# A hybrid decoder layer on eight cores: the first weights as one transfer of whole rows, activations in groups of one, three and four, and three dummy products behind six memsets

## Chip, cores and metric

The kernel runs on all 8 cores of one Trainium2 chip, with the same program on each core. The metric is the device time of the slowest core in microseconds (us). Each of a core's engines has its own instruction stream: TensorE (PE, with its weight loads shown as PEld), VectorE (DVE), ScalarE (ACT), GpSimd (POOL) and SyncE (SP, which here only issues transfers and waits).

## What is computed

One layer of a decoder in float32: RMS norm, a projection to pooling inputs, queries, keys, values and gates, a multi-scale causal pooling branch beside a sliding-window attention branch with sinks, both gated and summed, an output projection, and a gated feed-forward part with a short convolution.

```python
h = rmsnorm(x, g_mix)
z = h @ w_in
u, q, k, v, gl = jnp.split(z, SPLITS, axis=-1)
a = pool_mix(u, pool_prefix, pos0, w_pool_grp, pool_scale)
o, k_state, v_state = attend(q, k, v, sinks)
ga, gb = jnp.split(jax.nn.sigmoid(gl), N_BRANCHES, axis=-1)
mixed = ga * (a @ w_branch_pool) + gb * (o @ w_branch_attn)
x = x + mixed @ w_out
f, conv_state = conv_ffn(x, conv_prefix, g_ffn, w_up, conv_w, conv_b, w_down)
x = x + f
```

D_MODEL is 1024, D_FF 2816, the prompt has 1024 tokens; there are 8 further sequences of 8 new tokens each. The end is `rmsnorm(x, g_final)`.

## The kernel before, in words

Each core takes 128 prompt tokens, one sampled sequence (8 tokens), 2 halo tokens, and 128 earlier tokens for keys and values: 266 columns (`COLS`), of which 138 (`OWN`) go through the whole layer. The activations `xT` lie as 8 row groups of 128 channels (`KD = 8`), each 128 partitions x 266 columns. All weights stream from HBM as pairs of units of 1 MB (`weights[i]`, 128 partitions x 2048 floats, 16 tiles of 128 x 128) into a ring of 11 slots (`RING`). SP issues them in the order of use and refills a slot once PE has finished its two units (`units_done`).

Pair 0 holds the tiles of keys and values, turned so that tiles 2n and 2n + 1 belong to row group n. SP issues it in four quarters of 4 tiles, alternating with four parts of `xT` of two row groups each (L268 to L270). Then come pairs 1 and 2, the tables, the caches, pairs 3 and 4, and so on (L271 to L287). Pair 1 holds q0 and q1, pair 2 q2 and q3, pair 3 u0 and u1.

At the start DVE sets `ones` and `eps`, PE runs `WARM = 8` dummy products on `ones` (L339), and then the first real products: for each of the 8 row groups one product for the keys (L345) and one for the values (L348), each with 266 columns. A product in float32 is two passes in the trace, so a count of 2 there is one product. Before row group n PE waits for `xg_done` (DVE has multiplied this row group by the gain, L591) and for the quarter of the weights. DVE waits for the gain vector `vec` (issued on ACT's queue, L494) and the part of `xT`. ACT squares `xT` two row groups at a time (L498) and DVE sums the squares into one row group (L597, L598), which a product with `ones` (L360) sums over channels; behind it ACT and DVE form the inverse root `inv`, with which DVE scales each projection as it reads it out.

Behind the keys and values PE runs q0, the sum product, q1 to q3 (L329, 138 columns), three transposes, u0 and so on. POOL clears `qx` (L776), and has nothing more to do until the values have been read out; it writes `hn`, the normed activations for the gates, at L787. The first reader of the late part of `vec` is DVE's step on the scores behind L636.

Of the kernel before, what the change touches and what calls it, by code (L numbers as in the profile page):

```python
# [14 lines left out]
KD = D // P  # L15
# [61 lines left out]
AUX = 3  # L77
SCORES = 4

WARM = 8  # L80

Y_PARTS = [slice(0, 3), slice(3, 6), slice(6, KD)]
Y_STORES = [slice(0, 384), slice(384, 768), slice(768, KD * OWN)]
# [16 lines left out]
V_CONV = V_PSCALE + NG  # L100
V_SINK = V_CONV + 4 * 2 * NFF
V_SINKX = V_SINK + NKV * NQ
N_VEC = V_SINKX + 1
# [9 lines left out]
class Chain:  # L113
# [5 lines left out]
    def link(self, instruction):  # L119
        instruction.then_inc(self.done, 1)  # L120
        self.count += 1
        self.engine.wait_ge(self.done, self.count)


def hybrid_layer(nc, x, weights, vectors, tables, pool_w, pool_state, conv_state, cache_k, cache_v,
                 y_out, u_out, k_out, v_out, cache_k_out, cache_v_out, tail_out):
    with ExitStack() as ctx:
# [64 lines left out]
        def sem(name):  # L192
            return ctx.enter_context(nc.semaphore(name))


        x_in = [sem(f"x_in{n}") for n in range(4)]
        w_first = [sem(f"w_first{n}") for n in range(4)]
        w_in = [sem(f"w_in{n}") for n in range(RING)]
        vec_in, ident_in, table_in = sem("vec_in"), sem("ident_in"), sem("table_in")
        cache_in, pool_in, conv_in = sem("cache_in"), sem("pool_in"), sem("conv_in")  # L200
        stored, y_stored = sem("stored"), sem("y_stored")

# [23 lines left out]
                                                        sem("d_done"))  # L226
        sq_summed, prefix_done, tails_done = sem("sq_summed"), sem("prefix_done"), sem("tails_done")
        pool_step = sem("pool_step")

        block = ctx.enter_context(nc.Block())  # L230

# [32 lines left out]
        @block.sync  # L264
        def _(sp):

            first = weights[0].rearrange("p (t c) -> p t c", c=P)
            for n in range(4):  # L268
                sp.dma_start(xT[:, 2 * n:2 * n + 2, :], x[:, 2 * n:2 * n + 2, :]).then_inc(x_in[n], 16)  # L269
                sp.dma_start(ring[:, 0, 4 * n:4 * n + 4, :], first[:, 4 * n:4 * n + 4, :]).then_inc(w_first[n], 16)  # L270
            for i in range(1, PAIRS):  # L271
                if i >= RING:

                    sp.wait_ge(units_done, 2 * (i - RING) + 2)
                sp.dma_start(ring[:, i % RING, :, :], weights[i].rearrange("p (t c) -> p t c", c=P))\
                    .then_inc(w_in[i % RING], 16)

                if i == 2:
                    sp.dma_start(ident[:, :], tables[:, T_IDENT:T_MASK]).then_inc(ident_in, 16)
                    sp.dma_start(table[:, T_MASK:N_TABLE], tables[:, T_MASK:N_TABLE]).then_inc(table_in, 16)  # L280
                    sp.dma_start(ckT[:, :], cache_k).then_inc(cache_in, 16)
                    sp.dma_start(cv[:, :], cache_v).then_inc(cache_in, 16)
                elif i == 4:
                    sp.dma_start(pstate[:, :, :], pool_state).then_inc(pool_in, 16)
                    sp.dma_start(wgrp[:, :, :], pool_w).then_inc(pool_in, 16)
                elif i == RING:
                    sp.dma_start(cstate[:, :, :, :], conv_state).then_inc(conv_in, 16)  # L287

            for n in (0, 2):
                sp.wait_ge(scaled, n + 1)  # L290
                sp.dma_start(y_rows[:, Y_STORES[n]], yg_rows[:, Y_STORES[n]]).then_inc(y_stored, 16)
            sp.wait_ge(y_stored, 16 * len(Y_PARTS))
            sp.wait_ge(stored, 16 * 6)

        @block.tensor
        def _(pe):
            def weight(tile_no):

                pair, n = divmod(tile_no, 16)
                if pair == 0:  # L300
                    if n % 4 == 0:
                        pe.wait_ge(w_first[n // 4], 16)
                elif n == 0:
                    pe.wait_ge(w_in[pair % RING], landed(2 * pair))
                return ring[:, pair % RING, n, :]
# [29 lines left out]


            pe.wait_ge(ones_done, 1)
            for n in range(WARM):
                pe.matmul(PS[:, SCORES, 0:P], ones[:, :], ones[:, :], start=True, stop=True)  # L339

# [150 lines left out]

        @block.scalar
        def _(a):
            a.dma_start(vec[:, :], vectors).then_inc(vec_in, 16)  # L494
            for n in range(4):
                rows = slice(2 * n, 2 * n + 2)
                a.wait_ge(x_in[n], 16)
                a.activation(sqx[:, rows, :], xT[:, rows, :], ACT.Square).then_inc(x_sq, 1)  # L498

            def rough_inverse_root(n, cols):  # L500

                a.wait_ge(ssq_full, n)
                a.activation(rough[:, cols], PS[:, AUX, cols], ACT.Abs_reciprocal_sqrt, bias=eps[:, :], scale=1.0 / D)\
                    .then_inc(rough_done, 1)


            a.wait_ge(ones_done, 2)
            a.activation(unread[:, :], eps[:, :], ACT.Abs_reciprocal_sqrt)
            rough_inverse_root(1, slice(0, COLS))


            a.wait_ge(xmax_done, 1)
            a.activation(xprob[:, :], xprob[:, :], ACT.Exp, bias=xstat[:, 1:2], accum_out=xstat[:, 2:3])
            a.activation(xstat[:, 3:4], xstat[:, 3:4], ACT.Exp).then_inc(xexp_done, 1)
            for v in range(NKV):
                a.wait_ge(max_done, v + 1)
                heads = slice(v * NQ, (v + 1) * NQ)
                for c in range(NQ):
                    h = v * NQ + c
                    a.activation(prob[:, v, c, :], prob[:, v, c, :], ACT.Exp, bias=minus[:, h:h + 1],  # L520
                                 accum_out=psum[:, h:h + 1])
                a.activation(esink[:, heads], esink[:, heads], ACT.Exp).then_inc(exp_done, 1)

            for n in range(2 * KD):
                a.wait_ge(units_done, U_GATE + n + 1)
                a.activation(gates[:, n // KD, n % KD, :], acc(f"gate{n}")[:, 0:OWN], ACT.Sigmoid)\  # L526
                    .then_inc(free["act"], 1)


            for m in range(KD):  # L530
                wait_read(a, f"out{m}")
                gain = vec[:, V_GFFN + m:V_GFFN + m + 1]
                a.activation(h2g[:, m, :], x2[:, m, :], ACT.Copy, scale=gain).then_inc(h2g_done, 1)  # L533
            rough_inverse_root(2, slice(0, OWN))

            def last_tap(j):

                wait_read(a, f"up{j}")
                if j >= 2:

                    a.wait_ge(act_done, j - 1)
                for val in range(2):
                    a.activation(conv[:, j % 2, val, :], ext[:, j, val, CSTATE:EXT], ACT.Identity,  # L543
                                 bias=conv_vec[:, 3, val, j:j + 1], scale=conv_vec[:, 2, val, j:j + 1]).then_inc(tap_done, 1)

            def silu(j):
                a.wait_ge(taps_done, 2 * j + 1)
                a.activation(conv[:, j % 2, 0, :], conv[:, j % 2, 0, :], ACT.Silu).then_inc(silu_done, 1)

            for j in range(NFF):  # L550
                last_tap(j)
                if j >= 1:
                    silu(j - 1)
            silu(NFF - 1)


            a.activation(unread[:, :], eps[:, :], ACT.Abs_reciprocal_sqrt)
            for m in range(KD):
                a.wait_ge(y_added, m + 1)
                if m == KD - 1:  # L560
                    a.wait_ge(sq_summed, 2 * KD - 2)
                    a.activation(sq[:, m % 2, :], y2[:, m, :], ACT.Square).then_inc(last_sq, 1)
                a.activation(yg[:, m, :], y2[:, m, :], ACT.Copy, scale=vec[:, V_GFIN + m:V_GFIN + m + 1]).then_inc(yg_done, 1)  # L563
            rough_inverse_root(3, slice(0, OWN))
            a.wait_ge(scaled, 2)
            a.dma_start(y_rows[:, Y_STORES[1]], yg_rows[:, Y_STORES[1]]).then_inc(y_stored, 16)

        @block.vector
        def _(dve):
# [14 lines left out]

            dve.memset(ones[:, :], 1.0).then_inc(ones_done, 1)
            dve.memset(eps[:, :], EPS).then_inc(ones_done, 1)
            dve.wait_ge(vec_in, 16)
            for k in range(KD):
                if k % 2 == 0:
                    dve.wait_ge(x_in[k // 2], 16)  # L590
                dve.tensor_scalar(xg[:, k, :], xT[:, k, :], vec[:, V_GMIX + k:V_GMIX + k + 1], None, ALU.mult)\  # L591
                    .then_inc(xg_done, 1)
                if k >= 3 and k % 2:

                    n = k // 2
                    dve.wait_ge(x_sq, n + 1)
                    link(dve.tensor_tensor(sqx[:, 0:2, :], sqx[:, 0:2, :], sqx[:, 2 * n:2 * n + 2, :], ALU.add))  # L597
# [36 lines left out]


            dve.wait_ge(table_in, 16)  # L636

            def mask_scores(v):
                dve.wait_ge(scores_full, 1)
# [133 lines left out]
        def _(pool):  # L773
            chain = Chain(pool, pool_step)
            link = chain.link
            link(pool.memset(qx[:, :], 0.0))  # L776


            wait_read(pool, "v")
# [29 lines left out]
            for g, w in enumerate(WINDOWS):  # L809
                h = w // 2  # L810
                first = w - 1
# [187 lines left out]
```

## Time and profile before

| What | Value |
|---|---|
| Median of 3 runs | 240.59 us (239.25 to 242.6) |
| The profiled execution's own time | 240.13 us |
| Its span, on the slowest core (core 6) | 238.3 us |
| Spans of the eight cores | 235.5 to 238.3 us |
| PE busy | 224.4 us, 94% |
| DVE, ACT, POOL busy | 88.4, 56.0, 30.8 us |
| Moved by DMA | 60.34 MB, mean 253 GB/s |

The page of the profile describes one execution on its slowest core. Busy shares are of the span, and the chain is followed back from the last instruction to whatever released each step. All times of single instructions are counted from the start of the span. The views by core differ only in the first 30 us, so the rows below come mostly from there and from several cores.

### The profile page before, as it was taken

To read this page: it belongs to the slowest core of one execution; us is meant where nothing else is said; L and a number is where in the kernel's file an instruction comes from. 1 tells how busy PE (TensorE), PEld (TensorE's weight loads), DVE (VectorE), ACT (ScalarE), POOL (GpSimd) and SP (SyncE) were. 2 spreads that over 40 slices of the span, in tenths; PEclk is the share of its full clock that TensorE was granted. 3 is DMA by queue.
4 is the path that set the end of the run, shared out by engine and by line. 5 is a ranking of instruction groups with operands and counts; after the bars stand their busy time and mean duration, and the time that the engine had idled before them with its cause. 6 is when DMAs were issued, how large, how long until landed. Compare 5 with 4: busy or idle time off the path is not lost.

```text
span 238.3 us, 4400 instructions; the slowest of 8 cores (235.5 to 238.3 us)
## 1 busy us (share of the span) xinstructions
PE 224.4 (94%) x1818; PEld 218.7 (92%) x1818; DVE 88.4 (37%) x304; ACT 56.0 (23%) x136; POOL 30.8 (13%) x74
## 2 busy tenths in 40 slices
PE   6667999999999999999999999999999999999990
PEld 5556989999979999999999999999999999999980
DVE  1420639905120343112464554646556461000013
ACT  3230203710001000223542332424233251000010
POOL 0000540781000000442000000000000022111110
PEclk9799999999999999999999999999999999999996
DMA  6999999999999999999999999988988870000002
GB/s 128 245 307 322 311 269 299 331 321 308 332 337 318 326 337 345 330 340 330 329 329 340 322 340 298 297 285 272 309 250 285 269 268 0 3 0 3 0 0 95
DMA packets 10675, 60.34 MB, mean 253 GB/s; under 512 B 1504, under 2 KB 2416, under 8 KB 3872
## 3 DMA queue, kind: packets, MB, share of 16 engines
q1 hardware_dynamic: 10080, 58.92, 77.6%
q0 software_dynamic: 288, 0.84, 0.9%
q8 instruction: 14, 0.23, 0.4%
q10 hardware_dynamic: 288, 0.31, 0.4%
q14 instruction: 5, 0.04, 0.1%
HBM read 58.66 MB, written 1.40 MB: 252 GB/s over the span
## 4 chain that ended last, share of the span: by engine, by line
PE 84%; DMA 6%; DVE 3%; ACT 3%; SPq 2%; issue 0%; DVEq 0%
PE PS L329 63%; PE PS L482 17%; DMA ring<-weights 6%; ACT prob L520 2%; SPq L270 1%; PE PS L378 1%; PE PS L432 1%; PE PS L405 1%; SPq L269 1%; ACT L526 1%; DVE big L647 0%; DVE prob L640 0%; DVE yg L768 0%; PE PS L417 0%; PE PS L490 0%
## 5 line engine op out<-in xcount | busy, mean ns | idle before, releaser
L329 PE MATMUL PS<-h2g,ring 128*128 128x138 f32 x704 | 83.4, 280 | 0.0
L329 PEld LDWEIGHTS PS<-h2g,ring 128*128 128x128 f32 x704 | 83.2, 189 | 0.0
L482 PE MATMUL PS<-act,ring 128*128 128x136 f32 x352 | 40.9, 279 | 0.0
L482 PEld LDWEIGHTS PS<-act,ring 128*128 128x128 f32 x352 | 40.8, 190 | 0.0
L543 ACT ACTIVATE conv<-ext,vec 128x138 f32<-128x138 f32 x44 | 19.7, 495 | 52.1 <-DVE ext L725 52.1
L329 PEld LDWEIGHTS PS<-hn,ring 128*128 128x128 f32 x256 | 30.6, 189 | 1.3 <-issue 0.8
L329 PE MATMUL PS<-hn,ring 128*128 128x138 f32 x256 | 31.5, 281 | 0.2 <-ACT gates L526 0.2
L737 DVE SCALAR_TENSOR_TENSOR conv<-ext,vec,conv 128x138 f32<-128x138 f32 x88 | 27.8, 358 | 0.8
L329 PE MATMUL PS<-xg,ring 128*128 128x138 f32 (+1 forms) x128 | 17.0, 288 | 1.6 <-DMA ring<-weights 1.6
L724 DVE TENSOR_TENSOR ext<-PS,inv 128x138 f32<-128x138 f32 x22 | 6.6, 302 | 32.0 <-PE PS L329 32.0
L329 PEld LDWEIGHTS PS<-xg,ring 128*128 128x128 f32 x128 | 16.2, 189 | 2.5 <-DMA ring<-weights 2.1
L329 PE MATMUL PS<-mixed,ring 128*128 128x138 f32 x128 | 15.3, 280 | 0.0
L329 PEld LDWEIGHTS PS<-mixed,ring 128*128 128x128 f32 x128 | 15.2, 189 | 0.0
L762 DVE TENSOR_TENSOR y<-PS,x 128x8 f32<-128x8 f32 x8 | 1.3, 167 | 34.3 <-PE PS L482 34.3
L849 POOL COPY tails<-ext 128x44 f32<-128x44 f32 x2 | 0.5, 266 | 82.2 <-DVE ext L725 82.2
L526 ACT ACTIVATE gates<-PS 128x138 f32<-128x138 f32 x16 | 4.4, 286 | 27.3 <-PE PS L329 27.2
L345 PE MATMUL PS<-xg,ring 128*128 128x266 f32 x16 | 5.9, 458 | 4.8 <-DMA ring<-weights 4.8
L712 DVE TENSOR_TENSOR branch<-PS,gates 128x276 f32<-128x276 f32 x8 | 3.6, 446 | 17.9 <-PE PS L329 17.9
L563 ACT ACTIVATE yg<-y,vec 128x138 f32<-128x138 f32 x8 | 3.3, 408 | 28.6 <-DVE y L763 28.6
L533 ACT ACTIVATE h2g<-x,vec 128x138 f32<-128x138 f32 x8 | 3.3, 410 | 27.4 <-DVE x L719 27.4
L345 PEld LDWEIGHTS PS<-xg,ring 128*128 128x128 f32 x16 | 3.4, 222 | 6.2 <-issue 5.5
L329 PE MATMUL PS<-aT,ring 128*128 128x138 f32 x64 | 8.8, 280 | 0.0
(136 smaller groups left out, 177.7 us busy)
## 6 DMA issues: line engine op xcount, KB each, us to landing
ring<-weights SPq DMA_DIRECT2D x53, 1024.0 KB, 17.8
xT<-x SPq DMA_DIRECT2D x4, 266.0 KB, 7.1
ring<-weights SPq DMA_DIRECT2D x4, 256.0 KB, 7.8
u<-uext POOLq DMA_DIRECT2D x1, 336.0 KB, 8.5
table<-tables SPq DMA_DIRECT2D x1, 297.0 KB, 15.8
wgrp<-pool_w SPq DMA_DIRECT2D x1, 256.0 KB, 18.2
y<-yg SPq DMA_DIRECT2D x1, 192.0 KB, 1.9
y<-yg ACTq DMA_DIRECT2D x1, 192.0 KB, 2.2
```

The costliest lines, as they stand in the source:

```text
L269: sp.dma_start(xT[:, 2 * n:2 * n + 2, :], x[:, 2 * n:2 * n + 2, :]).then_inc(x_in[n], 16)
L329: ins = pe.matmul(out, w, row(n), start=n == 0, stop=n == count - 1)
L345: ins = pe.matmul(keys, weight(2 * n), xg[:, n, :], start=first, stop=last)
L482: ins = pe.matmul(acc(f"down{m}")[:, 0:TOKENS], w, act[:, k, :], start=k == 0, stop=k == NFF - 1)
L520: a.activation(prob[:, v, c, :], prob[:, v, c, :], ACT.Exp, bias=minus[:, h:h + 1], accum_out=psum[:, h:h + 1])
L526: a.activation(gates[:, n // KD, n % KD, :], acc(f"gate{n}")[:, 0:OWN], ACT.Sigmoid)\
L533: a.activation(h2g[:, m, :], x2[:, m, :], ACT.Copy, scale=gain).then_inc(h2g_done, 1)
L543: a.activation(conv[:, j % 2, val, :], ext[:, j, val, CSTATE:EXT], ACT.Identity, bias=conv_vec[:, 3, val, j:j + 1], scale=conv_vec[:, 2, v ...
L563: a.activation(yg[:, m, :], y2[:, m, :], ACT.Copy, scale=vec[:, V_GFIN + m:V_GFIN + m + 1]).then_inc(yg_done, 1)
L712: dve.tensor_tensor(branch[:, m % 2, :, :], acc(f"branch{m}")[:, 0:2 * OWN].rearrange("p (a n) -> p a n", a=2), gates[:, :, m, :], ALU.mul ...
L724: dve.tensor_tensor(ext[:, j, 0, CSTATE:EXT], acc(f"up{j}")[:, 0:OWN], inv[:, 0:OWN], ALU.mult)
L737: ins = dve.scalar_tensor_tensor(rows, ext[:, j, val, tap:tap + OWN], conv_vec[:, tap, val, j:j + 1], rows, ALU.mult, ALU.add)
```

## The change

The four alternating pieces of `xT` and of pair 0 are replaced. SP now issues row group 0 of `xT`, then the whole pair 0 in one transfer of full rows (128 rows of 8 KB), then row groups 1 to 3, then 4 to 7. PE waits once for pair 0. ACT fetches only the first 28 columns of `vec` (all gains); the other 185 columns go on SP's queue behind the table, and DVE waits for them before it reads scores. The dummy products are three in place of eight, and wait until POOL has cleared `hn` six times, each time behind the end of the last.

```diff
-WARM = 8
+TICKS, WARM = 6, 3
+
+X_PARTS = [slice(0, 1), slice(1, 4), slice(4, KD)]
...
-            for n in range(4):
-                sp.dma_start(xT[:, 2 * n:2 * n + 2, :], x[:, 2 * n:2 * n + 2, :]).then_inc(x_in[n], 16)
-                sp.dma_start(ring[:, 0, 4 * n:4 * n + 4, :], first[:, 4 * n:4 * n + 4, :]).then_inc(w_first[n], 16)
+            for n, part in enumerate(X_PARTS):
+                sp.dma_start(xT[:, part, :], x[:, part, :]).then_inc(x_in[n], 16)
+                if n == 0:
+                    sp.dma_start(ring[:, 0, :, :], first).then_inc(w_first, 16)
...
                     sp.dma_start(table[:, T_MASK:N_TABLE], tables[:, T_MASK:N_TABLE]).then_inc(table_in, 16)
+                    sp.dma_start(vec[:, V_CONV:N_VEC], vectors[:, V_CONV:N_VEC]).then_inc(vec_in, 16)
...
-                    if n % 4 == 0:
-                        pe.wait_ge(w_first[n // 4], 16)
+                    if n == 0:
+                        pe.wait_ge(w_first, 16)
...
             pe.wait_ge(ones_done, 1)
+            pe.wait_ge(paced, TICKS)
             for n in range(WARM):
...
-            a.dma_start(vec[:, :], vectors).then_inc(vec_in, 16)
+            a.dma_start(vec[:, 0:V_CONV], vectors[:, 0:V_CONV]).then_inc(gain_in, 16)
             for n in range(4):
                 rows = slice(2 * n, 2 * n + 2)
-                a.wait_ge(x_in[n], 16)
+                for i, part in enumerate(X_PARTS):
+                    if part.start <= rows.stop - 1 < part.stop:
+                        a.wait_ge(x_in[i], 16)
...
-            dve.wait_ge(vec_in, 16)
+            dve.wait_ge(gain_in, 16)
             for k in range(KD):
-                if k % 2 == 0:
-                    dve.wait_ge(x_in[k // 2], 16)
+                for i, part in enumerate(X_PARTS):
+                    if k == part.start:
+                        dve.wait_ge(x_in[i], 16)
...
             dve.wait_ge(table_in, 16)
+            dve.wait_ge(vec_in, 16)
...
             link(pool.memset(qx[:, :], 0.0))
+            for n in range(TICKS):
+                pool.memset(hn[:, :, :], 0.0).then_inc(paced, 1)
+                pool.wait_ge(paced, n + 1)
```

On SP's queue, at the start of the program, these transfers stand in a row before. The names are destination and source, the shape is partitions x floats.

```order
1 L269 DMA xT<-x 128x532
2 L270 DMA ring<-weights 128x512
3 L269 DMA xT<-x 128x532
4 L270 DMA ring<-weights 128x512
5 L269 DMA xT<-x 128x532
6 L270 DMA ring<-weights 128x512
7 L269 DMA xT<-x 128x532
8 L270 DMA ring<-weights 128x512
9 L275 DMA ring<-weights 128x2048 x2
10 L279 DMA ident<-tables 128x128
11 L280 DMA table<-tables 128x594
12 L281 DMA ckT<-cache_k 128x128
```

And with the change, up to the same transfer of the cache:

```order
1 L272 DMA xT<-x 128x266
2 L274 DMA ring<-weights 128x2048
3 L272 DMA xT<-x 128x798
4 L272 DMA xT<-x 128x1064
5 L279 DMA ring<-weights 128x2048 x2
6 L283 DMA ident<-tables 128x128
7 L284 DMA table<-tables 128x594
8 L285 DMA vec<-vectors 128x185
9 L286 DMA ckT<-cache_k 128x128
```

Eight transfers became four, the whole of pair 0 moved ahead of row groups 1 to 7, and the late part of `vec` came in ahead of the cache.

On PE, from the dummy products to the second row group, the program has before:

```order
1 L339 MATMUL PS<-ones 128x128 [waits ones_done]
2 L339 MATMUL PS<-ones 128x128 x7
3 L345 MATMUL PS<-xg,ring 128x266 [waits w_first0,xg_done]
4 L348 MATMUL PS<-xg,ring 128x266
5 L345 MATMUL PS<-xg,ring 128x266 [waits xg_done]
6 L348 MATMUL PS<-xg,ring 128x266
7 L345 MATMUL PS<-xg,ring 128x266 [waits w_first1,xg_done]
```

With the change it has:

```order
1 L345 MATMUL PS<-ones 128x128 [waits paced,ones_done]
2 L345 MATMUL PS<-ones 128x128 x2
3 L351 MATMUL PS<-xg,ring 128x266 [waits w_first,xg_done]
4 L354 MATMUL PS<-xg,ring 128x266
5 L351 MATMUL PS<-xg,ring 128x266 [waits xg_done]
6 L354 MATMUL PS<-xg,ring 128x266
7 L351 MATMUL PS<-xg,ring 128x266 [waits xg_done]
```

The first dummy now waits for POOL too, five dummies are gone, and the waits for quarters 1 to 3 are gone while the first one covers all of pair 0.

## Rows read from the trace of the kernel before

**Rows 1.** The page, the chain that ended last, by line:

```profile
PE PS L329 63%; PE PS L482 17%; DMA ring<-weights 6%; ACT prob L520 2%; SPq L270 1%; PE PS L378 1%; PE PS L432 1%; PE PS L405 1%; SPq L269 1%; ACT L526 1%; DVE big L647 0%; DVE prob L640 0%; DVE yg L768 0%; PE PS L417 0%; PE PS L490 0%
```

**Rows 2.** Spans by core, core 7:

```profile
core 7: 235.8 us, clock 0.987
```

**Rows 3.** Timeline of PE, core 6: start, us, what, [idle before]:

```profile
1.06 3.78 PE L339 MATMUL PS<-ones 128*128 128x128 f32 x16 [1.06 <-DVE eps L586]
7.79 0.69 PE L345 MATMUL PS<-xg,ring 128*128 128x266 f32 x2 [2.94 <-DMA ring<-weights]
...
20.66 2.15 PE L329 MATMUL PS<-xg,ring 128*128 128x138 f32 x16 [1.64 <-DMA ring<-weights]
...
29.07 1.21 PE L329 MATMUL PS<-xg,ring 128*128 128x153 f32 x8
```

**Rows 4.** Timeline of PE, core 2, keys and values, then q0:

```profile
6.77 1.23 PE L345 MATMUL PS<-xg,ring 128*128 128x266 f32 x2 [1.93 <-DMA ring<-weights]
...
11.21 1.23 PE L345 MATMUL PS<-xg,ring 128*128 128x266 f32 x2 [0.55 <-DMA ring<-weights]
...
16.51 0.61 PE L345 MATMUL PS<-xg,ring 128*128 128x266 f32 x2
...
19.20 2.04 PE L329 MATMUL PS<-xg,ring 128*128 128x138 f32 x16
```

**Rows 5.** Timeline of PE, core 7, keys and values, then u0:

```profile
8.32 1.22 PE L345 MATMUL PS<-xg,ring 128*128 128x266 f32 x2 [3.65 <-DMA ring<-weights]
...
11.61 0.61 PE L345 MATMUL PS<-xg,ring 128*128 128x266 f32 x2
...
26.74 2.32 PE L329 MATMUL PS<-xg,ring 128*128 128x153 f32 x16 [0.70 <-DMA ring<-weights]
```

**Rows 6.** Timeline of PE, core 3, keys and values:

```profile
8.91 1.23 PE L345 MATMUL PS<-xg,ring 128*128 128x266 f32 x2 [4.07 <-DMA ring<-weights]
...
15.11 0.61 PE L348 MATMUL PS<-xg,ring 128*128 128x266 f32 x2
```

**Rows 7.** Stretches of core 6: busy us, then granted clock, DMA share, GB/s:

```profile
0.00:5.00 5.00, 3.78 (x16) 3.49 (x16) 0.17 (x2) 1.53 (x2) 0.41 (x5) 1.00 0.59 126
5.00:10.00 5.00, 2.21 (x7) 1.81 (x8) 1.97 (x5) 1.05 (x2) 0.00 (x0) 0.88 0.92 213
10.00:15.00 5.00, 5.00 (x18) 3.77 (x16) 2.40 (x6) 1.79 (x3) 0.00 (x0) 0.78 1.03 308
```

**Rows 8.** The same view of core 2:

```profile
0.00:5.00 5.00, 3.78 (x16) 3.49 (x16) 0.80 (x4) 1.93 (x2) 0.41 (x5) 1.00 0.52 117
5.00:10.00 5.00, 3.23 (x7) 2.52 (x8) 1.34 (x3) 0.65 (x1) 0.00 (x0) 1.00 0.92 138
```

**Rows 9.** Line L270, core 6, the last quarter of pair 0:

```profile
L270 SPq DMA_DIRECT2D ring<-weights x1: 782/782/782, 4.3 to 4.3; - x1
...
DMA to landing us min/median/max: 12.5/12.5/12.5
```

**Rows 10.** Line L275, core 6, pair 3:

```profile
L275 SPq DMA_DIRECT2D ring<-weights x1: 707/707/707, 12.5 to 12.5; - x1
...
DMA to landing us min/median/max: 16.0/16.0/16.0
```

**Rows 11.** Groups of POOL by form, core 6: count, busy us, mean ns:

```profile
L787 POOL TENSOR_TENSOR hn<-xg,inv 128x1104 f32<-128x1104 f32 x1 | 2.3, 2339 | 0.0
...
L776 POOL MEMSET qx<- 128x128 f32 x1 | 0.2, 204 | 0.3 <-POOLq L970 0.3
...
L970 POOL MEMSET const-float32-0.0<- 128x1 f32 x1 | 0.1, 98 | 0.2 <-issue 0.2
```

**Rows 12.** Timeline of POOL, core 6, two chained steps:

```profile
43.16 1.34 POOL L812 TENSOR_TENSOR sum<-uext 128x668 f32<-128x668 f32 x1
44.59 0.32 POOL L815 TENSOR_SCALAR sum<-sum 128x153 f32<-128x153 f32 x1
```

**Rows 13.** Timeline of DVE, core 6, the first step on the scores:

```profile
33.36 1.23 DVE L640 SCALAR_TENSOR_TENSOR prob<-PS,table 128x1024 f32<-128x1024 f32 x1 [1.56 <-PE PS L378]
```

More of the change, by code:

```diff
@@ L193, in sem @@
             return ctx.enter_context(nc.semaphore(name))
-        x_in = [sem(f"x_in{n}") for n in range(4)]
-        w_first = [sem(f"w_first{n}") for n in range(4)]
+        x_in = [sem(f"x_in{n}") for n in range(len(X_PARTS))]
+        w_first = sem("w_first")
         w_in = [sem(f"w_in{n}") for n in range(RING)]
-        vec_in, ident_in, table_in = sem("vec_in"), sem("ident_in"), sem("table_in")
+        vec_in, gain_in, ident_in, table_in = sem("vec_in"), sem("gain_in"), sem("ident_in"), sem("table_in")
         cache_in, pool_in, conv_in = sem("cache_in"), sem("pool_in"), sem("conv_in")
@@ L228, in hybrid_layer @@
         pool_step = sem("pool_step")
+        paced = sem("paced")
         block = ctx.enter_context(nc.Block())
```

## The prediction, made before the changed kernel was run

> **What bounds the kernel now.** I read the chain of waits first. It is PE's products almost throughout, and beside them one other thing of size: 6% of the span is transfers of weights [rows 1]. I then read PE's timeline of the first 30 us to see where these lie. On core 6, the slowest, PE has its dummies at 1.06, waits for weights until 7.79, again within keys and values, and again until 20.66 for pair 1; u0 begins at 29.07 [rows 3]. From there to the end of the span are 238.3 - 29.1 = 209.2 us of products without a stop that matters. I checked that sum on core 7: u0 at 26.74 [rows 5], and its span of 235.8 us [rows 2] gives 209.1, so the cores differ only ahead of u0. So the time is the start of u0 on the slowest core plus 209.2, plus 1.8 that the profiled execution lasts beyond its span (240.13 - 238.3): **time = start of u0 + 211.0**. That is 240.1 for the kernel before; the median of its runs is 0.46 higher.
>
> The start of u0 is bounded by two things. One is PE's own work from its first real product: 16 products at 0.45 us each at the upper clock (six of them on core 2 from 16.51 to 19.20 [rows 4]) are 7.2, and from q0 to u0 are 29.07 - 20.66 = 8.4 [rows 3], together **15.6 us**. The other is the landing of pair 3, at 12.5 + 16.0 = 28.5 on core 6 [rows 10], 0.6 before it was needed; core 7 did wait for it, 0.70 us [rows 5]. Both count from the same slow stretch: from 5 to 10 us the transfers move 213 GB/s on core 6 and 138 on core 2, with DMA shares of 0.92, while 10 to 15 us shows 308 GB/s [rows 7, 8].
>
> The 13.5 us by which 29.1 exceeds 15.6 are, on core 6, 7.8 until the first product, and 5.7 of waits within the work and of low clock. The low clock is read from the pace of the products: the six on core 2 from 11.21 to 16.51 take 0.88 us each in place of 0.45 [rows 4] (its clock column reads 1.00 there all the same [rows 8], so I go by the pace). These are the levels of 1.2 and 2.4 GHz. The dummies end at 4.85 [rows 3], PE stands idle, and core 2's first product already runs low.
>
> **The first product.** Before, it needed 256 KB of weights, a first part of `xT` and `vec`. Now it needs row group 0 (133 KB), 14 KB of gains, and all 1024 KB of pair 0, 1171 KB or 1.20 MB. At the rates of before, core 6 has moved 0.63 MB by 5 us, and the rest takes 0.57 / 0.213 = 2.7: 7.7 us. Core 2 has 0.585 MB and then 0.615 / 0.138 = 4.5: 9.5 us [rows 7, 8]. A transfer lands with its last engine, and that lags the bytes: the 0.64 MB ahead of the first product were moved by 5.1 us on core 6 and 5.4 on core 2, and the products began at 7.79 and 6.77 [rows 3, 4], so 1.4 to 2.7 later. The last quarter lands at 4.3 + 12.5 = 16.8 [rows 9], though its 2.25 MB were through by 10 + 0.55 / 0.308 = 11.8 [rows 7], 5.0 later. Bounds: at 308 GB/s from 2 us on and a lag of 1.4, it lands at 7.3; at the old rates with lags of 2.7, 10.4 to 12.2. The stage now has 512 packets in place of 1024 (128 per transfer, eight transfers before, four now), and a stalled packet carries four times the bytes of a weight packet of before; but no row shows an 8 KB packet in that stretch. I take **10.0** for the slowest core, near the end that the rows of the stretch itself give.
>
> The Trainium skill (HBM Reference, Specifications) states an effective 358 GB/s per core; by that estimate 1.20 MB would be in by 5.4 and pair 0 would land before the dummies are over, which would make 237.6. The trace disagrees for this stretch, 138 to 213 GB/s, so the sum does not use it.
>
> **The dummies.** POOL's memset of 1104 columns is in no row. From below: 128 columns cost 204 ns and one column 98 [rows 11], so 0.83 ns a column, 1.02 us. From above: the product of two operands over the same tile, 2.34 us [rows 11]. I take 1.02, since it is the same operation, plus 0.09 for each wait on itself, as POOL's chained steps stand apart by (43.16 + 1.34 to 44.59 [rows 12]): 6 x 1.11 = 6.7, from 1.0 on, so the dummies start at 7.7. Eight took 3.78 [rows 3], so three take 1.4 and end at **9.1**, before the 10.0; they cost nothing as long as pair 0 lands later. The five removed dummies cost nothing before either, they ended 2.9 us before the weights were there.
>
> **The clock.** With no gap in PE's work, the low pace ended 3.3 us after the first product on core 7 (8.32 to 11.61) and 6.2 on core 3 (8.91 to 15.11) [rows 5, 6]. Counted from 7.7, it would end between 11.0 and 13.9, if the 0.9 between dummies and products does no harm. From 10.0 on that is 1.0 to 3.9 us at half pace, of which half is lost: 0.5 to 1.95. For the slowest core I take **1.9**.
>
> **Waits inside.** Row groups 1 to 3 (399 KB) follow pair 0 on the queue; at 308 GB/s they land 1.3 later, plus DVE's gain multiply, while PE is 1.8 in row group 0 at low pace. No term, up to 1 us in the range. Row groups 4 to 7 need 1.8 more, against 7 us of PE's work. ACT's squares now all start late, but the sum product stands behind q0, some 9 us after the first product. The late part of `vec` is one more transfer on SP's queue ahead of pair 3, which landed at 28.5; the reader begins at 33.36 [rows 13]. Its 92 KB were on ACT's queue before, so pair 3 has the same bytes ahead of it. POOL is free until the values are read, 15 us after its memsets.
>
> **Sum.** 10.0 + 15.6 + 1.9 = 27.5 for u0 on the slowest core, and pair 3 must be there by 27.5, 1.0 earlier than now, which the shorter stage would give. 27.5 + 211.0 = 238.5, against 240.1. The median stood 0.46 above the profiled time, so I forecast **239.0 us**. Its own range: from 9.1 + 15.6 + 0.5 + 211.0 = 236.2 upward to about 239.8. Chance **0.50**.
>
> **Rivals.** (1) *The stretch stays as slow, byte for byte.* For: DMA share 0.92 with the engines inside packets, whose sizes might not matter. Then pair 0 lands at 10.4 to 12.2 and pair 3 at 28.5 as before: 28.5 + 211.0 = 239.5 by the one, 12.2 + 15.6 + 1.9 + 211.0 = 240.7 by the other. No change, **240.4** with the offset. Against: an engine had 64 packets in this stage and now has 32 (transfers times 128 rows over 16 engines), and the last quarter's 5.0 of lag gathered over them. Chance 0.29.
>
> (2) *The clock stays low through the keys and values.* Three dummies are little, and a gap before the products may undo them. Core 2 ran low from 6.77 to 16.51 with a gap of 0.55 in it; from its first product to q0 it took 12.4 in place of 7.2, so 4.7 lost besides the gap [rows 4]. Then 10.0 + 15.6 + 4.7 + 211.0 = 241.3, **241.7** with the offset. Chance 0.13. The Trainium skill (TensorE: Matmul & The Clock Gate, Part 1) says that "the default state is throttled, and activity releases the throttle"; by that rule the products start low here and fewer dummies release it later. Core 2's pace agrees with it.
>
> (3) *The memsets take PE's start.* If a memset costs what the two-operand step costs, the dummies begin at 1.0 + 6 x 2.43 = 15.6 and end at 17.0, and pair 0 has long landed. The place is PE's wait for `paced`, with every product of the kernel queued behind it. 17.0 + 15.6 + 1.9 + 211.0 = 245.5, **2.2% slower**. It delays PE from 1.2 us per memset on, and beats the old start of u0 (29.1, so a first product at 11.6) from about 1.4 on. The rate of the small memset speaks against it. Chance 0.05.
>
> The remaining 0.03 is that the slowest core has a late engine as core 6 had, or more, whatever the order.
>
> **Range and chances.** The forecast's bound and the offset give 236.7 at the low end, and rival 2 closes the high end: **236.8 to 241.7**, which leaves out rival 3, the rest, and the tails of the first two. A change of 2% (4.8 us) is about what separates a change from none here. Faster by that needs 235.8, u0 at 24.8 on the slowest of eight cores, less than 9.1 + 15.6 with no low clock at all: 0.02. Slower by it is rival 3 and part of the rest: 0.05. Within: 0.93.
>
> **What would show it.** In the changed profile: memsets of about 1.0 us on POOL, dummies at 7.7, the first product at 9 to 10 released by the weights and not by the dummies; no wait for weights inside keys and values; the pace at 0.45 by 14 us; the start of u0 between 26 and 28 on all cores; span minus start of u0 still 209.2. Wrong would be a stop at row group 1, a wait of u0 for pair 3 at 28 or later, POOL as the releaser of the first products, or a different length behind u0.

## The result, and the profile after

The changed kernel takes 240.51 us in the median of 21 runs, the kernel before 239.76 in the median of its 21 beside it. The ratio is 1.0042, with a 95% interval of 1.0021 to 1.0062: slower by 0.4%, where 0.7% faster was forecast. All ratios here leave out executions in which cores were held at a lower clock for tens of microseconds (e4 below had 8 such of 13, and its profile is of one, so only cores of its undisturbed die are read) and those more than 1.5% above the fastest of the same kernel. The second part takes out the two longest runs of the kernel before, 242.1 and 242.6 us; with them in, the ratio of the means is 1.0030, which is still slower, by less.

The chain of waits of the page, which answers to [rows 1], now has another transfer in it:

```profile
PE PS L334 63%; PE PS L488 17%; DMA xT<-x 4%; PE PS L351 2%; PE PS L354 2%; ACT prob L528 2%; PE PS L384 1%; PE PS L438 1%; PE PS L411 1%; ACT L534 1%; DVE big L657 0%; DVE prob L650 0%; PE PS L423 0%; DVE yg L778 0%; PE PS L496 0%
```

Before, the chain went through weights, 6%. Now it goes through the activations, 4%, and through the products of keys and values (L351, L354). The spans by core, the shortest and the longest:

```profile
core 3: 234.6 us, clock 0.995
...
core 7: 238.1 us, clock 0.994
```

The clock beside each span is the mean of the clock granted to TensorE. So a core of the changed kernel can be done 3.5 us ahead of another, with the same work. The timeline of PE (start, duration, line, operation, idle before) shows where. Core 7, the slowest, to be held against [rows 3]:

```profile
7.58 1.62 PE L345 MATMUL PS<-ones 128*128 128x128 f32 x6 [7.58 <-POOL hn L788]
9.16 1.23 PE L351 MATMUL PS<-xg,ring 128*128 128x266 f32 x2
10.18 1.09 PE L354 MATMUL PS<-xg,ring 128*128 128x266 f32 x2
11.85 1.25 PE L351 MATMUL PS<-xg,ring 128*128 128x266 f32 x2 [0.58 <-DVE xg L600]
...
17.15 0.61 PE L351 MATMUL PS<-xg,ring 128*128 128x266 f32 x2
...
20.74 2.04 PE L334 MATMUL PS<-xg,ring 128*128 128x138 f32 x16
...
29.04 2.25 PE L334 MATMUL PS<-xg,ring 128*128 128x153 f32 x16
```

And core 3, the fastest:

```profile
8.99 1.09 PE L351 MATMUL PS<-xg,ring 128*128 128x266 f32 x2
9.88 0.92 PE L354 MATMUL PS<-xg,ring 128*128 128x266 f32 x2
10.91 0.72 PE L351 MATMUL PS<-xg,ring 128*128 128x266 f32 x2
11.46 0.61 PE L354 MATMUL PS<-xg,ring 128*128 128x266 f32 x2
```

Both start their first product within 0.2 us of each other. Core 3 passes from row group 0 to row group 1 with a stop of 0.1 us and is at the upper pace from about 10.9 on. Core 7 reaches row group 1 at 11.85, after a stop, and stays at the low pace (a duration of 1.09 and not 0.61) until 17.1. From its first product to q0 it takes 11.6 us where 16 products at 0.45 need 7.2: 4.4 lost. Core 3 loses 1.1. Not all of this distance comes from the stop: core 3's second product (0.92) is already getting faster before core 7 stops at 11.3, and core 7's second (1.09) is not. Cores without a stop differ among themselves as well, as is seen below.

The stop ends once row groups 1 to 3 have landed and DVE has multiplied row group 1. The chain of waits in order of time, core 7, start and duration:

```profile
1.65 9.77 DMA xT<-x
```

They landed at 11.4. Pair 0 had landed at 1.2 + 7.8 = 9.0 (L274, core 7):

```profile
L274 SPq DMA_DIRECT2D ring<-weights x1: 419/419/419, 1.2 to 1.2; - x1
...
DMA to landing us min/median/max: 7.8/7.8/7.8
```

On the eight cores pair 0 landed at 8.0 to 9.3, and row groups 1 to 3 landed 1.9 to 3.0 later. Pair 3, issued at 8.5, was in at 25.4, from the same view of lines as [rows 10], where it was 28.5:

```profile
L279 SPq DMA_DIRECT2D ring<-weights x1: 695/695/695, 8.5 to 8.5; - x1
...
DMA to landing us min/median/max: 16.9/16.9/16.9
```

The stretch from 5 to 10 us moves 253 GB/s on core 7, and 223 to 264 on the eight cores, against 138 to 213 before [rows 7, 8] (busy times, then clock, DMA share, GB/s):

```profile
5.00:10.00 5.00, 2.42 (x8) 2.12 (x9) 0.40 (x1) 0.00 (x0) 2.32 (x3) 1.00 0.96 253
```

And the memset that no row of before had, in the groups of POOL by form (busy us, mean ns):

```profile
L788 POOL MEMSET hn<- 128x1104 f32 x6 | 6.1, 1024 | 0.3
```

**How the slowest of eight decides.** The time is that of the slowest core, so one late core of eight is enough. I counted the cores with a span over 237.4 us, a line between the bulk at 235 to 236.5 and the late ones at 238 to 240. Of the kernel before (89 executions of the three sessions below, those over the 1.5% counted too) it is 17% of the cores, and 19 executions had none. Of the changed kernel it is 40%, and each of its 19 executions had at least one. The mean core is only 0.3 us later (236.45 before, 236.75 after); the time of the slowest is made by the late ones.

| Kernel | Ratio to before | 95% interval | Median us | Cores over 237.4 |
|---|---|---|---|---|
| changed | 1.0042 | 1.0021 to 1.0062 | 240.5 | 40% |
| e1 transfers only | 1.0021 | 0.9992 to 1.0049 | 240.8 | 54% |
| e2 dummies only | 0.9986 | 0.9951 to 1.0021 | 240.5 | 11% |
| e3 filler at row group 1 | 0.9952 | 0.9922 to 0.9983 | 238.9 | 1% |
| e4 long dummies | 1.0016 | 0.9978 to 1.0054 | 241.1 | 30% |
| e5 four groups first | 1.0024 | 0.9982 to 1.0066 | 240.8 | 27% |
| e6 row group 1 alone | 0.9974 | 0.9928 to 1.0020 | 238.7 | 6% |
| e7 longer stop | 1.0068 | 1.0027 to 1.0109 | 242.1 | 83% |
| e8 long dummies and filler | 0.9916 | 0.9877 to 0.9955 | 238.3 | 0% |
| e9 group 1 alone and filler | 0.9924 | 0.9890 to 0.9958 | 238.7 | 0% |
| e10 long dummies, group 1 alone, filler | 0.9930 | 0.9894 to 0.9967 | 238.6 | 0% |
| e11 vector split only | 0.9990 | 0.9945 to 1.0034 | 240.9 | 24% |

The medians and the last column count the executions over the 1.5% too. Each ratio is to runs of the kernel before beside it; the medians of different sessions are less well compared, as the kernel before itself stood between 239.8 and 241.

### The profile page after: what moved, and what is told of

It is laid out like the page before. It is cut to its first block, busy times and chain, and to the rows that moved or that the text cites. A ratio compares the mean times of both kernels' runs of the same rounds, so it can differ in the third digit from the quotient of the medians.

```text
span 238.1 us, 4380 instructions; the slowest of 8 cores (234.6 to 238.1 us)
## 1 busy us (share of the span) xinstructions
PE 223.8 (94%) x1808; PEld 217.7 (91%) x1808; DVE 88.9 (37%) x304; ACT 55.8 (23%) x136; POOL 37.0 (16%) x80
## 4 chain that ended last, share of the span: by engine, by line
PE 88%; DMA 4%; DVE 3%; ACT 3%; SPq 0%; issue 0%; DVEq 0%
PE PS L334 63%; PE PS L488 17%; DMA xT<-x 4%; PE PS L351 2%; PE PS L354 2%; ACT prob L528 2%; PE PS L384 1%; PE PS L438 1%; PE PS L411 1%; ACT L534 1%; DVE big L657 0%; DVE prob L650 0%; PE PS L423 0%; DVE yg L778 0%; PE PS L496 0%
## 5 line engine op out<-in xcount | busy, mean ns | idle before, releaser
L334 PE MATMUL PS<-xg,ring 128*128 128x138 f32 (+1 forms) x128 | 16.9, 288 | 0.0
L334 PEld LDWEIGHTS PS<-xg,ring 128*128 128x128 f32 x128 | 16.3, 189 | 0.5 <-issue 0.3
L722 DVE TENSOR_TENSOR branch<-PS,gates 128x276 f32<-128x276 f32 x8 | 3.6, 446 | 17.9 <-PE PS L334 17.9
L334 PE MATMUL PS<-oT,ring 128*128 128x138 f32 x64 | 8.8, 280 | 0.0
L345 PE MATMUL PS<-ones 128*128 128x128 f32 x6 | 1.6, 443 | 7.6 <-POOL hn L788 7.6
## 6 DMA issues: line engine op xcount, KB each, us to landing
table<-tables SPq DMA_DIRECT2D x1, 297.0 KB, 15.6
```

What stands on the lines that cost most here:

```text
L334: ins = pe.matmul(out, w, row(n), start=n == 0, stop=n == count - 1)
L722: dve.tensor_tensor(branch[:, m % 2, :, :], acc(f"branch{m}")[:, 0:2 * OWN].rearrange("p (a n) -> p a n", a=2), gates[:, :, m, :], ALU.mul ...
```

## The experiments

The theory after the result, called A in the expectations: what eats the gain is a stop of PE soon after its first products, because the low pace then lasts some 4 to 7 us more, and lost time is the stop and half of the low pace. The rivals: the dummies cost (B) or helped (C); the order of the transfers is the whole of the change (D); only the length of the stop counts (E).

**e1: the changed transfers alone.**

```diff
-TICKS, WARM = 6, 3
+TICKS, WARM = 0, 8
...
-            pe.wait_ge(paced, TICKS)
```

> The changed transfers with the old dummies (eight, unpaced, no memsets). The changed kernel's slowest core took 29.0 us to u0: 9.2 to the first product, 0.6 of wait for row group 1, and low pace until 17.1. Theory A (the low pace and the wait for row group 1 cost the gain, whatever the three late dummies do): the first product comes with the weights at 8.0 to 9.3 and runs low, row group 1 still lands at 10.5 to 11.9, so 240 to 241, ratio to before 1.00 to 1.01. Rival B (the three late dummies are what costs): without them it is faster than the changed kernel by 1 us or more, 238.5 to 239.3. Rival C (the late dummies helped, by having PE busy from 7.6): slower than the changed kernel, 241 to 242.

The time is 1.0021 of before, 240.8 in the median. PE's timeline of core 5, which had u0 at 29.4:

```profile
8.89 1.23 PE L350 MATMUL PS<-xg,ring 128*128 128x266 f32 x2 [4.05 <-DMA ring<-weights]
...
12.09 1.25 PE L350 MATMUL PS<-xg,ring 128*128 128x266 f32 x2 [1.08 <-DVE xg L599]
```

The stop at row group 1 is there, now on all eight cores, and the first products come at the low pace. B is out: without the late dummies and their memsets it is not faster. The share of late cores is higher than with them (54% against 40%), and the mean core, 237.6, is 0.8 slower. So the late dummies helped the mean core, as C has it, but not the slowest one, where the time is taken: C wanted 241 to 242 there, and the ratios with and without them (1.0042, 1.0021) have overlapping intervals.

**e2: the late dummies alone**, with the transfers of before.

```diff
-WARM = 8
+TICKS, WARM = 6, 3
...
+            pe.wait_ge(paced, TICKS)
...
+            for n in range(TICKS):
+                pool.memset(hn[:, :, :], 0.0).then_inc(paced, 1)
+                pool.wait_ge(paced, n + 1)
```

> The old transfers in quarters with the three late dummies behind six memsets. First products at 9.0 in place of 6.8 to 9.2, and in return fewer stops inside keys and values, since the quarters land while the dummies run. Theory A (what counts is how long the low pace lasts, and a stop prolongs it): 239.0 to 240.0, about as before, as the low pace starts later but has fewer stops in it. Rival B (the late dummies cost): 240.5 or more. Rival D (the transfers' order is the whole of the change): exactly before, ratio 1.000 within 0.003, with the same scatter of runs as before (238.3 to 242.6).

0.9986, no difference that can be told, and 240.5 in the median, above what A allowed, at the edge of what B asked for, and within the ratio of D, though with less scatter (to 240.8) than D has. By the time alone neither half of the change can be told from the kernel before, so e1 and e2 do not decide between A, B and D; the spans and profiles tell more. The mean core is the better one (236.2), and two kinds of runs stand apart: 238.2 to 239.2 in the three where no core is late, 240 to 240.8 in the nine where one or more are. The late core in the profile is core 4:

```profile
15.01 0.61 PE L350 MATMUL PS<-xg,ring 128*128 128x266 f32 x2
17.49 0.69 PE L347 MATMUL PS<-xg,ring 128*128 128x266 f32 x2 [1.87 <-DMA ring<-weights]
...
20.67 2.15 PE L330 MATMUL PS<-xg,ring 128*128 128x138 f32 x16 [1.15 <-DMA ring<-weights]
...
29.54 1.67 PE L330 MATMUL PS<-xg,ring 128*128 128x153 f32 x11 [0.31 <-DMA ring<-weights]
```

It is at the upper pace by then; it waits for the last quarter of pair 0, for pair 1 and for pair 3. That is the second way of being late, which core 6 of the kernel before had too [rows 3, 9, 10]: an engine of the queue that has fallen behind. The trace has the landing of pair 3 by each of the 16 engines that bring it. On core 6 before, eight were in by 23.9, fifteen by 26.5 and the last at 28.5; on core 7 of the changed kernel eight by 23.7, fifteen by 25.3 and the last at 25.4. From row group 3 to u0 PE waited for weights (0.25 us or more) on 14 of the 24 cores of before, e2 and e11, whose pair 0 comes in quarters, and on none of the 40 of the changed kernel and of e1, e3, e5 and e6, whose pair 0 comes in full rows. So the new transfers take away one cause of late cores, the late engine, and bring another, the stop, since row groups 1 to 3 come in one transfer of 399 KB behind the whole of pair 0.

**e3: three dummies in the stop.**

```diff
+                if n == 0:
+                    for _ in range(3):
+                        pe.matmul(PS[:, SCORES, 0:P], ones[:, :], ones[:, :], start=True, stop=True)
```

> The changed kernel with three more dummies between row group 0 and row group 1, where the slowest core waited 0.6 us and others up to 1.2. At low pace they take 1.4 us. Theory A (the stop prolongs the low pace): on cores that stopped, the low pace ends earlier and the dummies fill the stop, on the others they cost up to 1.4; the slowest core improves by 1 to 2 us, 238.5 to 239.5. Rival E (the stop is too short to matter, the low pace ends when it ends): the dummies add 0.2 to 1.4 us to every core, 240.8 to 242.

0.9952, faster than the kernel before by 0.5%, as A has it; E would have made it slower. Core 7, the slowest at 236.9:

```profile
10.77 1.49 PE L359 MATMUL PS<-ones 128*128 128x128 f32 x6
12.05 1.09 PE L351 MATMUL PS<-xg,ring 128*128 128x266 f32 x2
...
13.74 0.61 PE L351 MATMUL PS<-xg,ring 128*128 128x266 f32 x2
```

Row group 1 starts at 12.05, later than on core 7 of the changed kernel (11.85), and q0 earlier by 1.6 (19.1 against 20.7), because the pace is up at 13.7 and not at 17.1. More work on PE, 3 products, made it faster. No core of the profile was at the low pace beyond 13.7.

**e4: 24 dummies from the start**, with the changed transfers.

```diff
-TICKS, WARM = 6, 3
+TICKS, WARM = 0, 24
...
-            pe.wait_ge(paced, TICKS)
```

> The changed transfers, and 24 dummies from 1.06 on without pacing: 0.47 us each at low pace, 0.24 at the upper, so PE is busy from 1.06 to between 8 and 9, just before pair 0 lands. Theory A (the low pace of the first real products is what eats the gain, up to 4.3 us on the slowest core): the products start at 9.2 at the upper pace, the stop at row group 1 is up to 2 us, u0 at 26 to 27.3, so 237.3 to 238.5. Rival F (the clock falls again in the stop at row group 1 whatever PE did before): 239.5 or more.

1.0016, no gain, so the expectation of A missed; F named what was seen, on some of the cores. Core 4:

```profile
1.06 7.73 PE L344 MATMUL PS<-ones 128*128 128x128 f32 x48 [1.06 <-DVE eps L593]
9.38 0.69 PE L350 MATMUL PS<-xg,ring 128*128 128x266 f32 x2 [0.59 <-DMA ring<-weights]
...
12.46 1.26 PE L350 MATMUL PS<-xg,ring 128*128 128x266 f32 x2 [1.94 <-DVE xg L599]
...
14.39 1.09 PE L350 MATMUL PS<-xg,ring 128*128 128x266 f32 x2
```

The first product has the upper pace, and behind a stop of 1.9 us the products are low again. On cores 5, 6 and 7 of the same die, with stops of 1.8, 1.5 and 0.8 us, they stayed up. So earlier work of PE does not make a stop harmless: A was right on the low pace and wrong in taking the stop for harmless at the upper one.

**e5: no stop possible at row group 1.** Four row groups come ahead of pair 0.

```diff
-TICKS, WARM = 6, 3
+TICKS, WARM = 7, 3
...
-X_PARTS = [slice(0, 1), slice(1, 4), slice(4, KD)]
+X_PARTS = [slice(0, 4), slice(4, KD)]
```

> The changed kernel with row groups 0 to 3 (532 KB) in one transfer ahead of pair 0 and 4 to 7 behind it, so that no stop is possible before row group 4, and seven memsets in place of six, so that the three dummies run from 8.7 to 10.2, up to the landing of pair 0 at some 10.2 to 10.9. Theory A (the stop behind row group 0 prolongs the low pace): with no stop it ends within 5.7 us of the first dummy, as on the cores without a stop so far, so by 14.4, and the slowest core has u0 at 27.9 to 28.3: 238.5 to 239.5, faster than the changed kernel by 1 to 2 although its first product comes 1.5 later. Rival G (what counts is when the first product starts): 1.5 later, so 241.5 to 242.5.

1.0024, 240.8 in the median, between what A and G had said. The stop came back in another place. Core 3, the slowest:

```profile
8.62 1.62 PE L345 MATMUL PS<-ones 128*128 128x128 f32 x6 [8.62 <-POOL hn L788]
11.25 1.23 PE L351 MATMUL PS<-xg,ring 128*128 128x266 f32 x2 [1.00 <-DMA ring<-weights]
...
16.70 0.75 PE L351 MATMUL PS<-xg,ring 128*128 128x266 f32 x2
...
29.63 0.56 PE L334 MATMUL PS<-xg,ring 128*128 128x153 f32 x3
```

Between the last dummy and the first product lies 1.0 us, and the low pace lasts to 16.7. The four cores whose first product followed the dummies at once (at 10.1) had the upper pace by 14.6 and u0 by 27.7; the four others began at 10.7 to 11.3, and three of them had u0 at 29.2 to 29.6. So a stop between dummies and products seems to act as one between products; e5 alone shows this.

**e6: row group 1 in a transfer of its own.**

```diff
-X_PARTS = [slice(0, 1), slice(1, 4), slice(4, KD)]
+X_PARTS = [slice(0, 1), slice(1, 2), slice(2, 4), slice(4, KD)]
```

> The changed kernel with row groups 1 to 3 in two transfers, group 1 alone (133 KB) and then 2 and 3 (266 KB). Theory A: row group 1 lands 0.5 to 1 us earlier than at 10.5 to 11.9, the stop shrinks to 0 to 0.7, the low pace ends earlier on most cores, 238.8 to 240.0. If a stop only moves on to row group 2 it is no better. Rival H (the landing of a part is set by a late engine or by the time a transfer takes to come in, not by its bytes): row group 1 lands as before, one more transfer, ratio to the changed kernel 1.000 within 0.004, 240.0 to 241.0.

238.7 in the median, just under A's range and against 240.5 of the changed kernel; the ratio to before, 0.9974, has 1 within its interval, as the runs are of two kinds again. In 7 of 12 no core was over 237.4 (238.0 to 239.1), in the others one or two (239.8 to 240.7). In the profile seven cores do not stop, and the eighth, core 5, does:

```profile
11.94 1.25 PE L351 MATMUL PS<-xg,ring 128*128 128x266 f32 x2 [0.77 <-DVE xg L600]
...
16.48 0.61 PE L354 MATMUL PS<-xg,ring 128*128 128x266 f32 x2
...
28.82 1.47 PE L334 MATMUL PS<-xg,ring 128*128 128x153 f32 x10
```

Its u0 is at 28.8, the others have it at 25.6 to 26.9: so that core with its stop of 0.8 us is 2 us later than the latest of the others. H is out.

**e7: a longer stop**, by exchanging the two last transfers.

```diff
-            for n, part in enumerate(X_PARTS):
+            for n, part in [(0, X_PARTS[0]), (2, X_PARTS[2]), (1, X_PARTS[1])]:
```

> The changed kernel with its last two transfers of the activations exchanged (groups 4 to 7 ahead of 1 to 3), which makes the stop at row group 1 longer by some 1.5 us. Theory A with the dose turned up: every core stops for 1.5 to 3 us, the low pace lasts on nearly all of them as it did on the slowest, until 16 to 18, and the slowest core loses the longer stop and more: 241.5 to 243.5, with hardly a core under 237 in span. Rival E (only the stop itself counts): 1.5 later at most, 241 to 242, and fast cores of 235 to 237 beside slow ones as before.

1.0068, the slowest of all, 242.1. Nearly every core is late now, 83%, and in the profile no core is under 237.7, as A has it; under E the fast cores would have stayed beside the slow ones. Core 1:

```profile
13.30 1.26 PE L351 MATMUL PS<-xg,ring 128*128 128x266 f32 x2 [1.88 <-DVE xg L600]
...
18.79 0.81 PE L351 MATMUL PS<-xg,ring 128*128 128x266 f32 x2
```

The profiles of the changed kernel, e1, e3, e6, e7 and e9 together are 48 cores whose first product was at the low pace. On the 19 with a stop of 0.5 us or more at row group 1, the upper pace came 5.6 to 10.1 us after the first product. On the 29 others, with no stop or one of up to 0.45, it came after 1.9 to 4.9. The two do not overlap. Within each the spread is wide, and what sets it is not known; in the kernel before one core without a stop took 6.2 [rows 6].

**e8: long dummies, and the stop filled**, with 8 dummies between row groups 0 and 1 on top of e4.

```diff
-TICKS, WARM = 6, 3
+TICKS, WARM = 0, 24
...
+                if n == 0:
+                    for _ in range(8):
+                        pe.matmul(PS[:, SCORES, 0:P], ones[:, :], ones[:, :], start=True, stop=True)
```

> The changed transfers, the 24 unpaced dummies that keep PE busy from 1.06 to 8 or 9, and 8 more dummies between row groups 0 and 1 (0.24 us each at the upper pace, 1.9 in all). The run with the long dummies alone had its slowest cores low again after the stop at row group 1, until 14.6 and 15.3. Theory A: with the stop filled the pace stays at 0.45 from the first product on; first product 8.1 to 9.6, row group 1 at 10.9 to 12.4, q0 by 18.7, u0 by 27.0: 237.0 to 238.2. Rival F (the clock falls whatever PE does in between): slowest core low until 15 again, 240.5 or more.

0.9916, 238.3 in the median, a tenth above A's range, with 238.7 as the highest. F is out. It differs from e4 by the filler alone, and core 6, the slowest, shows what it does:

```profile
9.44 0.61 PE L350 MATMUL PS<-xg,ring 128*128 128x266 f32 x2
...
10.34 1.95 PE L358 MATMUL PS<-ones 128*128 128x128 f32 x16
12.36 0.71 PE L350 MATMUL PS<-xg,ring 128*128 128x266 f32 x2
...
27.04 1.21 PE L334 MATMUL PS<-xg,ring 128*128 128x153 f32 x8
```

All products are at the upper pace, on all cores. What is lost from the first product to q0 is 1.8 to 2.5 us, all of it the filler and small stops.

**e9: row group 1 alone, and two dummies behind row group 0**, with the six memsets.

```diff
+X_PARTS = [slice(0, 1), slice(1, 2), slice(2, 4), slice(4, KD)]
...
+                if n == 0:
+                    for _ in range(2):
+                        pe.matmul(PS[:, SCORES, 0:P], ones[:, :], ones[:, :], start=True, stop=True)
```

> Row group 1 in a transfer of its own, and two dummies behind row group 0, with the three late dummies of the change. Row group 1 alone gave 238.0 when no core stopped and 240 when one did (1.0 us of stop, low pace until 15.7). Theory A: two dummies (0.9 us at low pace) cover most of such stops, so the runs at 240 go away; every core pays up to 0.9 at the start, so 238.2 to 239.0 with little scatter. Rival E (a short stop does not matter): 0.5 to 0.9 later than row group 1 alone in its good runs, with runs at 240 as before.

0.9924, 238.3 to 239.0: the runs at 240 that e6 had are gone, as A has it. The two dummies between the row groups take up to 0.9 us, and the mean core pays 0.2 for them (235.9 against 235.7 in e6).

**e10: the same with the long dummies and four fillers.**

```diff
+TICKS, WARM = 0, 24
+X_PARTS = [slice(0, 1), slice(1, 2), slice(2, 4), slice(4, KD)]
...
+                    for _ in range(4):
```

> The 24 unpaced dummies, row group 1 in a transfer of its own, and 4 dummies (0.94 us at the upper pace) behind row group 0 in place of 8. Theory A: row group 1 lands by 10.9 to 11.2 on most cores, so the first product at 8.5 to 9.4 is followed by row group 1 at 10.6 to 11.4, at the upper pace throughout, q0 by 17.9, u0 by 26.2: 237.0 to 238.0, 0.3 to 1 below the run with 8 dummies (238.3). Rival I (by now the landing of pair 3 at 25 to 27 or the first product bounds u0): 238.3 as before.

0.9930, 238.6 in the median, above A's range and not below e8, though its mean core is the lowest of all (235.2 against 235.7). In the profile five cores have a second stop, at row group 2 (0.3 to 0.8 us from start to start), whose transfer is now one later on the queue. The slowest, core 4, has q0 at 17.9 and u0 only at 27.5, 9.7 us later where the others take 8.3: it waited 1.2 us for weights, so full rows do not rule such waits out. So part of I holds: once the pace is up, the landings between q0 and u0 decide again on some cores. These runs do not tell which of e8, e9 and e10 is the best.

**e11: the vector split alone**, in the kernel before.

```diff
-            a.dma_start(vec[:, :], vectors).then_inc(vec_in, 16)
+            a.dma_start(vec[:, 0:V_CONV], vectors[:, 0:V_CONV]).then_inc(gain_in, 16)
...
+                    sp.dma_start(vec[:, V_CONV:N_VEC], vectors[:, V_CONV:N_VEC]).then_inc(vec_in, 16)
```

> The kernel before with nothing changed but the gain vector: 28 columns on ACT's queue, the other 185 behind the table on SP's. Both theories: DVE's first product waits 0 to 0.5 us less for the gains, nothing else moves, ratio 1.000 within 0.004 (238.3 to 242, with the old scatter). If it were faster or slower by more, the split would be part of the explanation.

0.9990 within 0.9945 to 1.0034. It takes no part in the explanation.

## Why the prediction was wrong

The direction was wrong. The time itself, 240.5, lay within the range of 236.8 to 241.7, but by the price of rival 2 at its high end and not by the sum. By its own steps:

- *Time = start of u0 + 211.0.* Right: 238.1 - 29.04 = 209.1 for core 7 after, against 209.2, and 29.04 + 211.0 = 240.0 where the profiled execution took 240.12.
- *The first product at 10.0 on the slowest core.* Too late by 0.8. It came at 9.16 there, right behind the landing of pair 0 (9.0), and at 9.0 to 9.4 on all.
- *The dummies.* Right in their times: memsets of 1.02 us, start at 7.58 (7.7 forecast). Rival 3 is out. But that they cost nothing holds only where pair 0 lands later. On cores 0, 3, 5 and 6 it was in at 8.0 to 8.5, and the first product began at 9.0, behind the dummies. In e1, without them, the earliest core began at 8.2.
- *Pair 3 by 27.5.* Right and more, 25.4. This is the gain that the change did bring; in the profile of e2, without it, the late engine sets the slowest core. Rival 1 is out as a mechanism, and that its number, 240.4, is the one measured is chance.
- *Waits inside: "No term, up to 1 us in the range".* This is the step that failed. I had row group 1 land 1.3 after pair 0, from its bytes at 308 GB/s, and a multiply behind it, against 1.8 of PE's work. It landed 2.4 later on core 7 (9.0 to 11.4), and 1.9 to 3.0 later on all cores, and PE stopped for 0.58. The stop itself was inside what I had allowed. What I had not seen is that it also acts on the next term.
- *The clock: 1.9.* Mis-sized, since it was taken from two cores without a stop and applied to a case with one. The loss from the first product to q0, stops included, was 4.4 on core 7 in place of 1.9. On the cores of the changed kernel that had hardly a stop (3 and 6) it was 1.1 and 2.2, on either side of the 1.9. The rows had the case: core 2 of before, with a stop of 0.55, was low for 9.7 us and lost 4.7 besides its stop [rows 4]. I gave it to rival 2 as a chance of 0.13; 40% of the cores were late, and with eight cores that means nearly every run. So rival 2's mechanism, with a stop inside the products as its trigger and not the few dummies, is what happened. e4 shows that more dummies ahead don't cure it on every core, e3 and e8 that dummies in the stop do, e7 that a longer stop makes it the rule.

- *Faster by 2% "needs 235.8, u0 at 24.8".* A slip: with the offset of 0.46 that the forecast uses, it is 24.3, and only then less than 9.1 + 15.6 = 24.7.
- *What would show it.* The pace was to be up by 14, and was up only at 15.9 to 17.1 on cores 0, 2 and 7. The start of u0 was to be 26 to 28 on all cores, and was 25.6 to 29.0. The stop at row group 1, named there as a sign of being wrong, was seen.

Two terms of opposite sign make the miss: 0.8 gained at the first product and 2.5 lost behind it (4.4 in place of 1.9). With 0.1 gained between q0 and u0 that is, to a tenth, the 1.5 from forecast (27.5) to measured u0 (29.04).

What stays open: whether it is the size of the packets, their number, or the order of the transfers that keeps an engine from falling behind; the runs change all three together. When the pace rises on a core without a stop is not known either (1.9 to 4.9 us after the first product). And why the transfers are slow between 4 and 10 us in either kernel is not known from these profiles.

## What to carry to other kernels

Where PE starts on data that is still arriving, look at the first stop behind the first product, not at the first product: a stop of 0.5 to 1 us went with 2 us lost and more, as the low pace went on behind it, and a few dummy products in that place (e3, e8) won more than they took. On several cores count the cores that are late, not the mean: a change that moves the mean by 0.3 us moved the share of late cores from 17% to 40%, and where there are two causes of lateness, dealing with one may show nothing in the time while the other is there (e2). When sizing a term from rows, take them from a core to which the same thing happened; the row with the stop in it was there.

## What the runs showed of the hardware

- The granted clock's column did not show the low pace: in the changed kernel core 7 has 1.00 from 5 to 10 us while its products take 1.09 to 1.23 us each and not 0.61. The trace's first record of the clock comes at 16.9 on that core and at 10.5 on core 3, each when the pace rises, so the column takes the time ahead of it for full clock. On core 6 of the kernel before it did show 0.88 and 0.78 [rows 7]. The products' durations were the better witness.
- Stops of 0.8 to 1.8 us left the upper pace as it was on three cores of e4, one of 1.9 us on a fourth ended it, and one of 1.9 us on core 6 of the kernel before, at 17.0, did not, so the length of the stop alone does not decide.
- With PE busy from the first microsecond the first real product was at the upper pace (0.61 to 0.69 us), and e10, with fillers and row group 1 alone, had the best mean core (235.2).
- A memset of POOL over 1104 columns took 1.02 us, on the straight line through those of 1 and 128 columns (98 and 204 ns [rows 11]), and beside one of them a single multiply of DVE took 1.07 on core 7 (0.36 to 1.07 over the cores), where in e1, without the memsets, it took 0.36 on all.
